# Column quarters of the matmul array for products with 30 and 4 output columns, in a two-block transformer kernel

## The edit

Four chunks at a time.

The forget logits leave the ring of weight tiles: their 1024 x 4 weights are loaded once, at the start, into `FAW`. Their eight chunk products and the 16 of each hidden layer are written with chunk c to the output partitions 32 (c mod 4) to 32 (c mod 4) + 31, so that a bank holds four partial sums. ScalarE copies the bank to SBUF, and a product with `STACK` (four 32 x 32 identities one above the other) adds the four parts; for the hidden layer it also transposes, in place of the transposes of before, and the Gelu moves behind it. The products of the compressed scores are issued alternately for the two halves of the partitions (`par`), into two banks, in place of one half after the other; VectorE's softmax steps of both halves are regrouped.

```diff
+FA_AT = 16
-         ("ksl", KSL, 128), ("kwn", KWN, 128), ("fa", FA, 4)]
+         ("ksl", KSL, 128), ("kwn", KWN, 128)]
...
+            def forget(g):
+                pb, _ = take(("quarters", g), (a_proj, ("quarters", g)))
+                w.wait_ge(*d_set["stack"])
+                w.wait_ge(*fa_in["fa"])
+                for c in range(8):
+                    q = c % 4
+                    k = e.matmul(pb[q * 32:q * 32 + 32, 0:T], FAW[:, 4 * c:4 * c + 32], HT[:, c, :], start=c < 4,
+                                 stop=c >= 4)
+                k.then_inc(*p_proj.mark("quarters", g))
+                state["spent"] += 2 * 4 * T / 2400.0
...
+                        if f == FA_AT:
+                            forget(g)
+                        feature(p_proj, ("feat", g, f), wv, j, P, (a_proj, ("feat", g, f)))
...
+                pb, _ = take(("feat", g, f), (a_proj, ("feat", g, f)))
+                w.wait_ge(*a_proj["quarters", g])
+                mm(pb[0:4, 0:T], STACK[:, 0:4], FW[g][:, 0, :], True, True).then_inc(*p_proj.mark("feat", g, f))
...
                     for m in range(2):
-                        k = e.transpose(pb[:, m * 32:m * 32 + 2 * nb], HB[g][kv][0:2 * nb, m * P:(m + 1) * P],
-                                        IDENT[0:2 * nb, 0:2 * nb])
+                        k = mm(pb[:, m * 32:m * 32 + 32], HB[g][kv][:, m * P:(m + 1) * P], STACK, True, True)
...
                     for c in range(16):
-                        k = mm(pb[0:2 * nb, 0:256], FB[:, kv, c, :], halves[c // 8][1][:, c % 8, :], c == 0, c == 15)
+                        q = c % 4
+                        k = e.matmul(pb[q * 32:q * 32 + 32, 0:256], FB[:, kv, c, :], halves[c // 8][1][:, c % 8, :],
+                                     start=c < 4, stop=c >= 12)
+                    state["spent"] += 4 * 4 * 256 / 2400.0
...
-                for par in range(2):
-                    pb, _ = take(("ce", g, par), (d_cmp, ("ce", g, par)))
-                    w.wait_ge(*d_cmp["kct", g, 1])
-                    for i in range(GB):
-                        for hh in range(3):
+                both = [take(("ce", g, par), (d_cmp, ("ce", g, par)))[0] for par in range(2)]
+                w.wait_ge(*d_cmp["kct", g, 1])
+                for i in range(GB):
+                    for hh in range(3):
+                        for par in range(2):
                             q = (2 * hh + par) // 3
-                            k = mm(pb[:, (i * 3 + hh) * 32:(i * 3 + hh) * 32 + ntot],
+                            k = mm(both[par][:, (i * 3 + hh) * 32:(i * 3 + hh) * 32 + ntot],
...
+            e.tensor_reduce(STACK, IDENT.rearrange("p (q m) -> p m q", q=4), AX, ALU.add).then_inc(*d_set.mark("stack"))
...
+                            e.activation(FW[g][:, 0, :], ps("quarters", g)[:, 0:T], ACT.Copy).then_inc(
+                                *a_proj.mark("quarters", g))
...
-                        k = e.copy(HID[:, kv, m, :].rearrange("p (q c) -> p q c", q=2)[:, :, c0:ntot],
-                                   ps("hidt", g, kv)[:, m * 32:m * 32 + 2 * nb].rearrange("p (q c) -> p q c", q=2))
+                        k = e.activation(HID[:, kv, m, :].rearrange("p (q c) -> p q c", q=2)[:, :, c0:ntot],
+                                         ps("hidt", g, kv)[:, m * 32:m * 32 + 2 * nb].rearrange(
+                                             "p (q c) -> p q c", q=2), ACT.Gelu_apprx_tanh)
...
-                    e.activation(HB[g][kv][0:2 * nb, :], ps("hid", g, kv)[0:2 * nb, 0:256],
-                                 ACT.Gelu_apprx_tanh).then_inc(*a_cmp.mark("hid", g, kv))
+                    e.activation(HB[g][kv], ps("hid", g, kv)[:, 0:256], ACT.Copy).then_inc(
+                        *a_cmp.mark("hid", g, kv))
...
+            e.dma_start(FAW[:, 0:32].rearrange("p (c n) -> p c n", n=4),
+                        a["w_in"].rearrange("(c p) n -> p c n", p=P)[:, :, FA:FA + 4]).then_inc(*fa_in.mark("fa"))
```

More of the change, by code:

```diff
@@ L353, in build @@
         IDENT, IOTA, EPS, LESS = FIX[:, 0:128], FIX[:, 128:256], FIX[:, 256:257], FIX[:, 257:258]
+        STACK = buf("STACK", 32)
+        FAW = buf("FAW", 64)
         SS = buf("SS", 32)
@@ L531, in build @@
         cw_in, ct_in, fg_in = signal("cw_in", 16), signal("ct_in", 16), signal("fg_in", 16)
+        fa_in = signal("fa_in", 16)
         nf_in, mix_in, gain_in = signal("nf_in", 16), signal("mixcon_in", 16), signal("gain_in", 16)
@@ L710, in project @@
                     i, wv = tile()
-                    for j in range((n + P - 1) // P):
-                        feature(p_proj, ("feat", g, f), wv, j, min(n, P), (a_proj, ("feat", g, f)))
+                    for j in range(n // P):
+                        if f == FA_AT:
+                            forget(g)
+                        feature(p_proj, ("feat", g, f), wv, j, P, (a_proj, ("feat", g, f)))
                         f += 1
                     last_use(i, p_proj, "feat", g, f - 1)
+                pb, _ = take(("feat", g, f), (a_proj, ("feat", g, f)))
+                w.wait_ge(*a_proj["quarters", g])
+                mm(pb[0:4, 0:T], STACK[:, 0:4], FW[g][:, 0, :], True, True).then_inc(*p_proj.mark("feat", g, f))
                 w.wait_ge(*d_set["sel"])
@@ L729, in compressed @@
                 ntot = c0 + nb
-                FB = FBF[g].rearrange("p (a b c) -> p a b c", a=2, b=16)[:, :, :, 0:2 * nb]
+                FB = FBF[g].rearrange("p (a b c) -> p a b c", a=2, b=16)
                 def turned(kv):
@@ L770, in compressed @@
                 w.wait_ge(*a_proj["feat", g, 14])
-                for par in range(2):
-                    pb, _ = take(("ce", g, par), (d_cmp, ("ce", g, par)))
-                    w.wait_ge(*d_cmp["kct", g, 1])
-                    for i in range(GB):
-                        for hh in range(3):
+                both = [take(("ce", g, par), (d_cmp, ("ce", g, par)))[0] for par in range(2)]
[3 more added lines that the diff above has]
+                        for par in range(2):
                             q = (2 * hh + par) // 3
-                            k = mm(pb[:, (i * 3 + hh) * 32:(i * 3 + hh) * 32 + ntot],
+                            k = mm(both[par][:, (i * 3 + hh) * 32:(i * 3 + hh) * 32 + ntot],
                                    QF[par * 64:par * 64 + 64, 5 + hh, i * P:(i + 1) * P],
                                    KCT[par * 64:par * 64 + 64, q * 31:q * 31 + ntot], True, True)
-                    k.then_inc(*p_cmp.mark("ce", g, par))
+                            if (i, hh) == (GB - 1, 2):
+                                k.then_inc(*p_cmp.mark("ce", g, par))
+                for par in range(2):
                     yield
@@ L1315, in blocks @@
                 w.wait_ge(*a_proj["feat", g, 1])
+                if nb < 16:
+                    e.memset(FBF[g].rearrange("p (n c) -> p n c", c=32)[:, :, 2 * nb:32], 0.0).then_inc(
+                        *d_cmp.mark("fz", g))
                 for kv in range(2):
@@ L1387, in compressed @@
                     e.tensor_reduce(cs, ce[:, :, 0:ntot], AX, ALU.max).then_inc(*d_cmp.mark("cx", g, par))
+                for par in range(2):
+                    ce, cs = CE[g][:, par, :, :], CS[:, par, :]
+                    cm = CM[g][:, par, :].rearrange("p (i c) -> p i c", c=32)
                     yield
@@ L1973, in vector @@
             e.memset(SS[:, 31:32], 1.0).then_inc(*d_set.mark("one"))
+            e.memset(FAW[:, 32:64], 0.0).then_inc(*d_set.mark("faw"))
             for v in (AH, UH, STP, VCB):
@@ L1981, in vector @@
                 *d_set.mark("sel"))
-            w.wait_ge(*d_set["sel"])
+            e.tensor_reduce(STACK, IDENT.rearrange("p (q m) -> p m q", q=4), AX, ALU.add).then_inc(*d_set.mark("stack"))
+            w.wait_ge(*d_set["stack"])
             for g in range(NG):
@@ L2094, in project @@
                 for name, c0, n in FEAT1:
-                    for j in range((n + P - 1) // P):
+                    for j in range(n // P):
+                        if f == FA_AT:
+                            w.wait_ge(*p_proj["quarters", g])
+                            e.activation(FW[g][:, 0, :], ps("quarters", g)[:, 0:T], ACT.Copy).then_inc(
+                                *a_proj.mark("quarters", g))
                         pb = ps("feat", g, f)
@@ L2100, in project @@
                         seen[name] = m + 1
[L2101 to L2104, removed]
+                        if name in ("ksl", "kwn"):
                             for q in range(2):
@@ L2119, in project @@
                 F0, F1 = FW[g][0:4, 0, :], FW[g][0:4, 1, :]
-                w.wait_ge(*a_proj["feat", g, f - 1])
+                catch_up("feat", g, f)
+                w.wait_ge(*p_proj["feat", g, f])
+                e.activation(F0, ps("feat", g, f)[0:4, 0:T], ACT.Identity,
+                             bias=COLS[0:4, COL["b_fa"]:COL["b_fa"] + 1]).then_inc(*a_proj.mark("feat", g, f))
+                w.wait_ge(*a_proj["feat", g, f])
```

(2 more changed lines are left out.)

## The computation

```python
h = rms_norm(x, norm1_g)
proj = h @ w_in + b_in
(qa, ka, va, fa, qb, ..., qc, kc_, vc_, ...) = split(proj)      # fa: 512 x 4
c = cumsum(log_sigmoid(fa))                                     # decay of the first branch
...
# compressed keys and values: 31 blocks of 32 tokens, stride 16, 2 groups of 64
blocks = kv[:, idx] + pe
flat = blocks.reshape(1, 31, 2, 32 * 64)
kc = gelu(flat @ w1) @ w2                                       # w1: 2048 x 256, w2: 256 x 64
...
s = einsum('bqgrd,bcgd->bgrqc', q, kc) * scale                  # 6 heads, 31 compressed keys
p_c = masked_softmax(s - slope * distance, end <= position)
o_c = p_c @ vc; importance = p_c @ overlap                      # choose 8 blocks of 64
```

## Where the time went without the edit

| | before |
|---|---|
| time, median of 3 runs | 2388.51 us (2384.59 to 2393.91) |
| the profiled execution | 2391.96 us, its span 2390.1 us |
| TensorE busy | 2160.2 us (90%), 8876 instructions |
| VectorE busy | 1493.6 us (62%) |
| ScalarE busy | 571.9 us (24%) |
| GpSimd busy | 903.7 us (38%) |
| mean DMA rate | 286 GB/s over the span |
| chain of waits, by engine | PE 49%, DVE 22%, DMA 19%, POOL 5% |

### Its profile

How to read it: one execution, slowest core, us unless ns; L and a number is a source line. 1 busy time by engine, 2 the same in 40 slices (tenths; PEclk the granted TensorE clock), 3 DMA queues, 4 the chain that set the end, 5 groups by cost and what they waited for, 6 DMA issues and landing times.

```text
span 2390.1 us, 24802 instructions
## 1 busy us (share of the span) xinstructions
PE 2160.2 (90%) x8876; PEld 1484.6 (62%) x8876; DVE 1493.6 (62%) x3434; ACT 571.9 (24%) x1582; POOL 903.7 (38%) x772
## 2 busy tenths in 40 slices
PE   8999999999999989889999999898544999999993
PEld 7778778846868866666588747657333644444441
DVE  1033221202437759999778768768999977666666
ACT  2242221103212112422122213111976600000000
POOL 0000000000004447866444465535665366555553
PEclk9999999999999988899999999899876999999997
DMA  6633344444348998998899999878998699999997
GB/s 192 185 102 115 115 150 157 143 151 146 129 141 315 338 335 318 378 378 305 321 341 357 334 398 362 318 272 318 332 357 312 223 389 401 409 409 409 409 407 282
DMA packets 296684, 684.33 MB, mean 286 GB/s; under 512 B 21233, under 2 KB 133873, under 8 KB 296305
## 3 DMA queue, kind: packets, MB, share of 16 engines
q0 software_dynamic: 110592, 402.70, 44.5%
q1 hardware_dynamic: 180192, 267.59, 32.5%
q10 hardware_dynamic: 5776, 12.45, 1.5%
HBM read 680.58 MB, written 2.10 MB: 286 GB/s over the span
## 4 chain that ended last, share of the span: by engine, by line
PE 49%; DVE 22%; DMA 19%; POOL 5%; issue 3%; ACT 2%; ACTq 0%; DVEq 0%; POOLq 0%
PE bank L661 36%; PE wide L661 11%; DVE SLOT L1952 10%; DMA SLOT<-in_peer_v,EI 9%; DMA SLOT<-in_peer_u,EI 7%; POOL SLOT L2552 5%; DVE ACC L1968 2%; DMA W<-in_w_in 2%; DVE X L1968 1%; DMA W<-in_w_down 1%; DVE T L1676 1%; DVE OH L1851 1%; DVE EX L1856 1%; PE bank L693 1%; DVE H L1878 1%
## 5 line engine op out<-in xcount | busy, mean ns | idle before, releaser
L2552 POOL DMA_INDIRECT SLOT<-in_peer_u,EI x512 | 608.4, 1188 | 1218.0 <-DVE EI L1865 748.7
L661 PE MATMUL bank<-HT,W 128*128 128x256 f32 x3104 | 705.7, 386 | 6.0 <-DVE HT L1295 3.2
L661 PEld LDWEIGHTS bank<-HT,W 128*128 128x128 f32 x3104 | 595.5, 194 | 95.1 <-issue 7.6
L2552 POOL DMA_INDIRECT SLOT<-in_peer_v,EI x256 | 295.1, 1153 | 245.4 <-DVE ACC L1968 102.6
L1952 DVE CUSTOM_DVE_ANT_0 SLOT<-SLOT,H 128x1024 f32<-128x1024 f32 x256 | 303.4, 1220 | 43.4 <-DMA SLOT<-in_peer_u,EI 43.0
L661 PE MATMUL bank<-H,SPREAD 128*128 128x512 f32 x680 | 304.0, 598 | 7.3 <-DMA H<-in_peer_v 6.9
L661 PEld LDWEIGHTS bank<-H,SPREAD 128*128 128x128 f32 x680 | 124.6, 190 | 180.9 <-issue 128.4
L661 PE MATMUL wide<-HT,W 128*128 128x256 f32 (+1 forms) x928 | 215.7, 387 | 5.0 <-DVE Y L1481 4.1
L1968 DVE SCALAR_TENSOR_TENSOR X<-SLOT,AA,X 128x1024 f32<-128x1024 f32 x128 | 164.4, 1284 | 83.0 <-DMA SLOT<-in_peer_v,EI 81.1
L661 PEld LDWEIGHTS wide<-HT,W 128*128 128x128 f32 (+1 forms) x928 | 177.3, 193 | 33.5 <-issue 6.4
L1952 DVE CUSTOM_DVE_ANT_0 SLOT<-SLOT,ACC 128x1024 f32<-128x1024 f32 x128 | 154.7, 1222 | 62.8 <-DMA SLOT<-in_peer_u,EI 62.6
(11 more groups left out here) (432 smaller groups left out, 2528.6 us busy)
## 6 DMA issues: line engine op xcount, KB each, us to landing
W<-in_w_in SPq DMA_DIRECT2D x68, 1024.0 KB, 7.8
W<-in_w_up SPq DMA_DIRECT2D x44, 1024.0 KB, 5.3
H<-in_peer_v SPq DMA_DIRECT2D x85, 512.0 KB, 6.8
JK<-in_peer_v SPq DMA_DIRECT2D x43, 512.0 KB, 6.7
W<-in_w_down SPq DMA_DIRECT2D x20, 1024.0 KB, 5.7
W<-in_peer_wq SPq DMA_DIRECT2D x16, 1024.0 KB, 5.8
W<-in_w_o SPq DMA_DIRECT2D x8, 1024.0 KB, 6.0
W<-in_w_out SPq DMA_DIRECT2D x8, 1024.0 KB, 6.2
```

The costliest lines, as they stand in the source:

```text
L661: return e.matmul(out, lhsT, rhs, start=start, stop=stop)
L2552: e.indirect_dma_start(out=SLOT_OF[s], out_offset=None, in_=a["peer_v_2"] if i >= P else a["peer_u_2"], in_offset=bass.IndirectOffsetOnAxi ...
```

## Timing with the edit

Run time stayed within half a per cent, down by 0.28%.

| | before | after |
|---|---|---|
| time, median of 20 runs each | 2388.26 us (2381.14 to 2394.55) | 2382.71 us (2376.88 to 2389.16) |
| ratio | | 0.9972, 95% interval 0.9962 to 0.9982 |
| span of the profiled execution | 2390.1 us | 2384.9 us |
| TensorE busy | 2160.2 us | 2139.0 us |
| VectorE busy | 1493.6 us | 1495.2 us |

The change is worth 5.6 us, a third of what was forecast. TensorE lost 21.2 us of busy time, so three quarters of that are somewhere else. The time is inside the range of the prediction, but the size of the change is not the forecast one.

A forecast was written before the change was run, and what follows sets the result against it. TensorE was taken to set the pace in group 0, with DMA and VectorE limiting group 1's gain. About 13 us plus 3 us gave 16 off 2388.5: 2373 us, 2361 to 2384 in 8 cases of 10.

The forecast's parts named there:

- the range of the prediction: Whole kernel: 2361 to 2384 us in 8 cases of 10, around a predicted 2373 us.
- The step that failed: Group 1: TensorE time saved as in group 0, but put-off gathers fall into the attention VectorE nearly fills; gain 3 us.
- weights would come no sooner: Group 1's hidden layer of the values: DMA engines at 1.05, so weights arrive no sooner despite saved matmuls.
- the 16 us forecast: Whole kernel: gain of 16 us off 2388.5, about 13 from group 0 and 3 from group 1.
- The first group's 13 us: Group 0, where TensorE sets the pace and a saved matmul shortens the run: gain of about 13 us.
- 16 products: Group 0's hidden layers: 16 products become four rounds, 7.1 us become about 2.0, twice, saving 10.2 us.
- the forget logits: Group 0: eight products, 3.6 us, become two rounds and one stack product, about 1.4 us, saving 2.2.
- the scores: Group 0's compressed scores: 1.5 us in each bank overlap in pairs, saving 1.5 us.
- the costs put against them at 1 us: Group 0: TensorE's wait for Gelu and stack product, and small forget-weight pieces at the start, cost about 1 us.
- the prediction's sum: Whole kernel: group 0's about 13 us plus group 1's 3 us make 16 us off 2388.5.
- The strongest way to be slower: Group 1: longer waits keep TensorE's clock lower and push gathers back beyond group 0's gain; about 2396 us, slower 0.08.

## Afterwards

### Why the prediction was wrong

**The main cause.** TensorE's program adds up a modelled time of its matmuls, and this sum decides how many gather steps of the first token group VectorE takes while the second group runs. The change gives 5.6 us and not 16 because it made this modelled time smaller along with the matmuls. Eight steps more than before (13 against 5) were left to the place behind the choice of experts in the second group, where TensorE and the rest wait for them: 17.4 us in place of 6.3. A lead of 17.2 us became one of 6.1. With the matmuls as changed and 16 us of modelled time added in the MLP of the second group, four steps were left, and the kernel took 2372.4 us, 0.9931 of the kernel before. The same addition in the kernel before brought nothing (1.0013), and the smaller modelled time alone, without any changed matmul, made the kernel before slower by 0.52%.

It also matters in which stage the steps are made up. With the changed matmuls and the old modelled time put back where it had been taken away, five steps were left again, but the second group's projection took 60 steps in place of 55 and 7.6 us more than in the changed kernel. The whole took 2378.1 us, 0.9954 of the kernel before. That gives back less than half of the missing 10 us, and the interval (0.9935 to 0.9973) overlaps that of the change (0.9962 to 0.9982).

**The step that failed** is the one on the second group. The prediction said of it that "the gather steps that the smaller modelled time leaves undone fall into a stage that VectorE nearly fills", the attention, and took a gain of 3 us for the group. That the steps would be put off was right. But the attention took only two more: 129 in place of 127, counting the products with rows of the first table and the sums over rows of the second together. The projection had taken 55 in place of 60, the merge and the MLP took 72 in place of 77 (each stage counted from the request for its first weights), and the eight that were missing ran on past the mixer into the queries. There each cost its full time of about 1.2 us, with waits for its data on top. Why the merge and the MLP took fewer stays open. In place of a gain of 3 us, the second group first gained 7.3 us (a lead of 9.3 us grew to 16.6) and then gave back about 11.

The prediction also held that weights would come no sooner in the second group's projection, where the DMA engines were at a share of 1.05. In fact, fewer gathers in the projection let them come sooner: the weights of the values' hidden layer landed up to 12.3 us after their issue in place of 16.0, and up to 10.8 us in the kernel before with the smaller modelled time alone. That is how the put-off steps bought time first. On the kernel before, the smaller modelled time alone brought the queries forward by 7.0 us and then cost 15.3.

That the lead at the queries, 16.6 us, is so near the 16 us forecast is luck: the first group gave 9.3 us and not 13, and the second 7.3 and not 3, for a reason that the prediction did not have.

**The first group's 13 us.** The terms of the matmuls held: 16 products went from 7.09 to 1.93 us (2.0 forecast), the forget logits from 3.6 to 1.7 (1.4 forecast), the scores from 3.0 to 1.5. Only 9.3 us arrived at the second group, since the costs put against them at 1 us came to about 4. The first projection products started 0.7 us later (16.46 in place of 15.78 us). The two pairs of stack products took 0.6 us more than the transposes in their place. The wait for the Gelu grew by 1.1 us. And one stretch of 32 matmul records in the mixer took 8.86 us in place of 7.17, at a granted clock of 0.81, where it was 1.00 before. These were read from the traces, not tried one by one, and the last is not shown to belong to the change: the kernel before took 8.86 us there too in another execution, with nothing changed ahead of the second group's MLP. Over all executions profiled, the second group's first weights were asked for at 725.6 to 727.9 us with the quarters in the first group and at 735.4 to 737.2 without, so the 9.3 us is uncertain by about 2.

**What the second group's quarters are worth by themselves** is less sure. With the old modelled time and quarters in both groups the kernel took 2378.1 us, and with quarters in the first group alone 2382.9 us. That would be 4.8 us, near the 3 us of the prediction, but by the ratios to the kernel before it is 0.33%, about 8 us, and their intervals (0.9935 to 0.9973 and 0.9972 to 1.0001) just touch. In the second of these kernels the first group's lead of 9.4 us had also shrunk to 2.9 at the queries, behind weights that landed up to 21.8 us after their issue. So the prediction's sum, which lets the first group's gain pass through whole and adds the second's, is not how the two combine.

**The strongest way to be slower**, that longer waits in the second group and gathers pushed back cost more than the first group gains, was not met as a whole. But half of it was there: the gathers pushed back cost about 11 us, more than the 7.3 us that the second group had gained.

The Trainium skill, in "Perfetto Trace Analysis", section "Optimization Strategy", says that a kernel can have regimes with different most-contended engines, and that interleaving them may help. The traces agree: after the change, DMA was at a share of 1.06 in the second group's projection with TensorE busy 7.27 of 15.36 us, TensorE filled 155.88 of 156.54 us of the MLP, and VectorE 27.05 of 29.16 us behind the choice of experts. With modelled time added in the MLP, the steps left for the last of these fell from 13 to four, and the kernel took 2372.4 us in place of 2382.7.

### What to carry to other kernels

When a kernel hands side work to another engine by a modelled time of its matmuls, a faster matmul changes that schedule too: count the side steps stage by stage before and after, and look at what is left where they must be finished. Side work put off freed the stage that it left here and was paid in full at the deadline, so put it where its engine and its transfers have room. A stage's lead is safe only when the next stage that everything waits for has been looked at; here most of it was lost about 770 us after the last of the matmuls that were made faster.

### What the runs showed of the hardware

Four column quarters with a different left and right side each ran nearly at once in float32: sixteen products of 256 columns took 1.93 us in place of 7.09, 3.7 times faster, with loads of 128x32 weights in between. The Trainium skill, in "TensorE: Matmul & The Clock Gate", section "Measured speedup vs the span model", has 2.38 times for three column tiles. No run here has three; with four, the 3.7 of this trace also falls a little short of the number of tiles.

The same wait of 0.99 us in the first group's mixer was followed by a granted clock of 1.00 over the next 7.2 us in one execution, and of 0.81 over 8.8 us in others. These are the products behind the wait in the kernel before, in the changed kernel, and in the kernel before with time added to the model in the second group's MLP, which is the same up to there:

```profile
654.90 7.17 PE L661 MATMUL bank<-HT,W 128*128 128x256 f32 x32
...
643.96 8.86 PE L665 MATMUL bank<-HT,W 128*128 128x256 f32 x32
...
651.41 8.86 PE L661 MATMUL bank<-HT,W 128*128 128x256 f32 x32
```

The levels are 1.2 and 2.4 GHz, so part of the slower stretches ran at the lower one. It was 1.7 us that no count of the matmuls shows, and the first and the third execution differ by it without a difference in the program up to there.
